# Other order and smaller pieces for the first late weight slabs of a decoder-layer kernel

## The chip, the cores and the metric

The kernel runs as one program on all 8 cores of a Trainium2 chip. Its time is the device time of the slowest core, in microseconds; a trace of one execution, taken on the slowest core (core 3), goes with it, and the other seven cores are recorded too. TensorE, VectorE (DVE), ScalarE (ACT), GpSimd (POOL) and SyncE (SP) each run a program of their own and wait for one another on semaphores. SyncE issues all loads and stores here, in the order of its program: a wait in it holds up everything behind it.

## What is computed

One inference step of one decoder layer, for a prompt of 512 tokens and 8 single-token samples, model width 1024. A combined projection feeds eight heads of dilated window attention and eight heads of a delta-rule state (RWKV-7); their outputs meet in an output projection, a layer norm, a gated convolutional FFN and a second layer norm.

```python
h, k_new, v_new, wkv_T = token_mixer(x, x_prev_row, k_cache, v_cache, wkv0, w_in, ...)
x1 = layer_norm(ALPHA * x + h, ln1_g, ln1_b)
f, conv_T = conv_ffn(x1, conv_prev, w_ffn_in, conv_w, conv_b, w_ffn_out)
y = layer_norm(ALPHA * x1 + f, ln2_g, ln2_b)
```

Inside `conv_ffn` one product makes 2 x 2816 columns, and a second one brings 2816 back to 1024. All is float32; where a product runs in the fast format, both factors are split into a high and a low part.

## The kernel before

Each core holds 64 prompt rows of its own and one sample. Its program has four stages. First, the projections: 17 weight tiles `w_raw` of 128 x 1024 floats (512 KB) stream through a ring of three, each issued by `weights` (line 605) when a slot is free; ScalarE makes the high part (line 753), VectorE the low part. Second, the token mixing: two waves of six halving steps, numbered 0 to 11, for the triangular inverse of the delta rule. In each step TensorE turns a matrix, ScalarE copies it to `xx` (line 991), TensorE multiplies (`halving`, `doubling`), VectorE masks and subtracts. Beside the steps run the attention heads (`att_scores`, `att_probs`, `att_values`, the last of which counts `a_pv` to 8) and the sample's path (its scores, its state update on VectorE, its sum `s_sum`). Third, the output projection, group norm and first layer norm. Fourth, the FFN and the second norm.

The weights of the third and fourth stage are 19 slabs of 128 x 4096 floats (2 MB; the last 1 MB): slabs 0 and 1 for the output projection, 2 to 12 for the first FFN product, 13 to 18 for the second. Slab 0 has a place of its own (`first_float`, where the attention's keys and values lay). The others go round a ring of five: `raw` holds three (slabs 1, 2 and 3 first, over the early attention and sample tiles), `raw_late` the next, `raw_last` the fifth. ScalarE makes each slab's high part (`slab_high`, line 1071; slab 0 in four pieces, line 1044), VectorE the low part. Slab 0's high part is made inside the last two halving steps, 10 and 11:

```python
def beside(i):
    ...
    if i in (STEPS - 2, STEPS - 1):
        wait_landed(ac, 0)
        ...
            ins = ac.activation(slab_high_half(0)[:, x], slab_raw(0)[:, x], ACT.Copy)
```

`beside(10)` stands in ScalarE's program ahead of the copies `xx` of step 11, `beside(11)` behind them. Slab 1 is converted after the last wave, slabs 2 and 3 after it, slab 4 after the first norm.

SyncE's program around the change: the sample state is stored (line 658, after `sdec_y`). Then it waits for the eighth attention product (`a_pv`, line 659), the sample's sum and 64 counts of `att_left`, four stores of 16 counts each, that one among them (line 661). Then `slab(0)` to `slab(3)` are issued one behind the other, each as one transfer (line 671); slab 4 when the last halving step is done (`xt_ready`). After `state_ready` and `y_ready` come the residual rows `xo` (line 681), the first norm's two rows `lnp` (line 683), the convolution state `cstate`, and the state's store. From slab 5 on each waits for the slab whose place it takes (`slab_used`). Layer norm 1 (`norm(0, xo)` on VectorE) waits for `xo` and `lnp`.

Of the kernel before, what the change touches and what calls it, by code (L numbers as in the profile page):

```python
# [16 lines left out]
D = 1024  # L17
# [3 lines left out]
H = 8  # L21
# [11 lines left out]
NR = 80  # L33
# [48 lines left out]
SLAB = KT * AW  # L82
# [8 lines left out]
RAW = 3  # L91
RING = RAW + 2
TOK = 3, 4
WARM_START, WARM_LN, WARM_CHAIN = 5, 4, 3
SPLIT_K = 6
LAST = N_LATE - 1


# [44 lines left out]
def layer(nc, a):  # L143
# [5 lines left out]
    def sb(stack, name, shape, dt=F32):  # L149
        return stack.enter_context(nc.sbuf_tensor(name, shape, dt))  # L150
# [126 lines left out]
            first_low = first_slab  # L277
    r2c = ExitStack()
    xo = sb(r2c, "xo", [NR, D])
    z = sb(r2c, "z", [NC, D])  # L280
    x1 = sb(r2c, "x1", [NC, D])
    lnp = sb(r2c, "lnp", [NR, 2, D])
    x1_hi = sb(r2c, "x1_hi", [P, KT, NC], F32R)
    x1_lo = sb(r2c, "x1_lo", [P, KT, NC], F32R)
    cstate = sb(r2c, "cstate", [P, FT, 2])
# [37 lines left out]
    with ExitStack() as later_on:  # L323
        x1_whole = sb(later_on, "x1_whole", [P, KT - SPLIT_K, NC])
    kr = sb(perm, "kr", [P, 2, 4 * OT])
# [14 lines left out]
    def slab_raw(l):  # L340

        return slab_place(l, first_slab, raw, raw_late, raw_last)
# [5 lines left out]
    def slab_high_half(l):  # L348
        return s_hi[:, (l - 1) % HIGH, :] if l else first_high[:, :]

    def wait_landed(engine, l):
        k = (l - 1) % RING if l else RING
        engine.wait_ge(slab_landed[k], 16 * ((l - 1) // RING + 1) if l else 16)

    def split_size(l):

        return SPLIT_K * AW if L_FF <= l < L_DOWN else slab_size(l)

# [83 lines left out]
    a_pv = sem("a_pv")  # L442
# [3 lines left out]
    slab_landed = [sem(f"slab_landed{k}") for k in range(RING + 1)]  # L446
    y_ready = sem("y_ready")
    xo_landed = sem("xo_landed")
    ln1_landed = sem("ln1_landed")
# [110 lines left out]
    sc_ps = sem("sc_ps")  # L560
# [39 lines left out]
    def _(sp):  # L600
# [55 lines left out]

        sp.wait_ge(sdec_y, 1)
        sp.dma_start(a["swkv_out"], swk[:, :, :]).then_inc(att_left, 16)
        sp.wait_ge(a_pv, H)
        sp.wait_ge(s_sum, 1)  # L660
        sp.wait_ge(att_left, 64)

        def slab(l):
            n = slab_size(l)
            if l == RING:

                sp.wait_ge(slab_used, 1)
            if l > RING:

                sp.wait_ge(slab_used, l - RING + 1)  # L670
            sp.dma_start(slab_raw(l)[:, 0:n], a["late"][l, :, 0:n]).then_inc(slab_landed[(l - 1) % RING if l else RING], 16)

        for l in range(RAW + 1):
            slab(l)

        sp.wait_ge(xt_ready, 2 * STEPS)
        slab(RAW + 1)

        sp.wait_ge(state_ready, NB)
        sp.wait_ge(y_ready, 1)  # L680
        sp.dma_start(xo[:, :], a["xo"]).then_inc(xo_landed, 16)
        for k, n in enumerate(("ln1_g", "ln1_b")):
            sp.dma_start(lnp[:, k, :], a[n].broadcast_to([NR, D])).then_inc(ln1_landed, 16)
        sp.dma_start(cstate[:, :, :], a["cstate"]).then_inc(xo_landed, 16)
        for p in range(2):
            sp.dma_start(a["wkv_out"][rows(p)], s0[rows(p), :, rows(p)]).then_inc(outs, 16)
# [9 lines left out]
        for k in range(2):  # L696
            x = slice(AW * k, AW * k + AW)
# [48 lines left out]
    def _(ac):  # L746
# [354 lines left out]
        for k in range(2):  # L1101
# [3 lines left out]
            own(x1_split)  # L1105
        ac.activation(x1_whole[:, :, :], banks[:, 5, (SPLIT_K - 4) * NC:4 * NC].rearrange("p (c t) -> p c t", c=KT - SPLIT_K),
                      ACT.Copy).then_inc(x1_split, 1)
# [593 lines left out]
    def _(pe):  # L1701
# [589 lines left out]
        def whole_product(l, k, first, last):  # L2291

            return mm(banks[0:NC, (l - L_FF) % 2, :], x1_whole[:, k - SPLIT_K, :], slab_raw(l)[:, k * AW:k * AW + AW], first, last)

        def ff_product(i):
# [4 lines left out]
            if i == 0:  # L2300

                for g in range(2):
                    pe.wait_ge(x1_split, g + 1)
                    for k in range(KT // 2 * g, min(KT // 2 * g + KT // 2, SPLIT_K)):
                        mm(banks[0:NC, 0, :], x1_hi[:, k, :], slab_high_half(L_FF)[:, k * AW:k * AW + AW], k == 0, False)
                pe.wait_ge(x1_split, 3)
                for k in range(SPLIT_K, KT):
                    whole_product(L_FF, k, False, False)
# [152 lines left out]
```

## Time and profile before

| what | us |
|---|---|
| median of two runs | 405.0 |
| the two runs | 401.19 and 408.81 |
| the profiled execution, its own time | 401.54 |
| its span on core 3, first to last instruction | 399.8 |
| spans of the eight cores | 393.9 to 399.8 |

The profiled execution's 401.54 us are the span and 1.7 us around it. Times in the rows below count from the start of the span of the core they belong to. Times in brackets are the idle time of the engine just ahead of an instruction, with what ended it; "issue" means that the profile shows nothing it waited for. In the windows, PEclk is the TensorE clock that was granted: 1.00 is 2.4 GHz, 0.50 is 1.2 GHz.

### The profile page before, as it was taken

Reading aid. Unit: us, or ns where it says so; the run is one execution under the profiler, and the core shown is the slowest. Engines: PE = TensorE matmul, PEld = TensorE weight load, DVE = VectorE, ACT = ScalarE, POOL = GpSimd, SP = SyncE. Lnnn points to the kernel's source line nnn. Section 1 sums busy time; section 2 is a strip of 40 time slices with the busy share of each in tenths; the row PEclk is TensorE's granted clock in tenths of the full one; section 3 lists DMA queues with packets and bytes.
Section 4 is the critical chain, followed back from the end, with each engine's and each line's share of the span. In section 5 each row is a group of like instructions: output and inputs, shape, how many; then the busy total and the mean of one; then the engine's idle time right before and its main releaser. Section 6 shows DMA issues by size and latency. Waiting matters only on the chain.

```text
span 399.8 us, 9124 instructions; the slowest of 8 cores (393.9 to 399.8 us)
## 1 busy us (share of the span) xinstructions
PE 378.8 (95%) x3906; PEld 297.6 (74%) x3906; DVE 281.7 (70%) x480; ACT 196.1 (49%) x261; POOL 19.8 (5%) x23
## 2 busy tenths in 40 slices
PE   7899999999999998999999999899999999999993
PEld 2799999999999987677689788798545555556550
DVE  1766973798976272587556566487889999989934
ACT  3566554356345246333534321277457657577701
POOL 0000000000000303010000000000100000000400
PEclk9999999999999999999999999699999999999997
DMA  7773342362120051010000005997958999999300
GB/s 203 262 241 130 106 151 73 122 201 103 52 107 2 28 151 29 17 30 17 15 16 2 16 4 202 318 346 231 283 211 255 381 344 341 330 343 339 158 2 27
DMA packets 11141, 61.82 MB, mean 155 GB/s; under 512 B 2774, under 2 KB 3186, under 8 KB 8156
## 3 DMA queue, kind: packets, MB, share of 16 engines
q1 hardware_dynamic: 11100, 61.23, 45.9%
q8 instruction: 31, 0.51, 0.5%
q14 instruction: 10, 0.08, 0.1%
HBM read 60.37 MB, written 0.85 MB: 153 GB/s over the span
## 4 chain that ended last, share of the span: by engine, by line
PE 70%; DVE 11%; DMA 7%; ACT 7%; issue 2%; SPq 1%; ACTq 0%; DVEq 0%
PE banks L1703 66%; DMA raw<-in_late 3%; DMA x_raw<-in_x 3%; DVE slab_lows L1157 2%; ACT s_hi L1071 2%; PE banks L1955 1%; DMA w_raw<-in_w 1%; DVE last_low L1157 1%; DVE late_low L1157 1%; ACT xx L991 1%; PE banks L2025 1%; PE banks L1916 1%; ACT hu L1088 1%; DVE conv L1160 1%; DVE own_lo L1157 1%
## 5 line engine op out<-in xcount | busy, mean ns | idle before, releaser
L1703 PE MATMUL banks<-x_hi,w_hi 128*128 128x258 f32 x272 | 76.6, 289 | 1.8 <-ACT x_hi L844 1.8
L1703 PE MATMUL banks<-x_lo,w_hi 128*128 128x258 f32 x272 | 76.8, 284 | 1.4 <-DVE x_lo L1157 1.4
L1703 PE MATMUL banks<-x_hi,w_lo 128*128 128x258 f32 x272 | 76.7, 284 | 0.0
L1703 PEld LDWEIGHTS banks<-x_hi,w_hi 128*128 128x128 f32 x272 | 50.7, 189 | 4.5 <-issue 3.4
L1703 PEld LDWEIGHTS banks<-x_lo,w_hi 128*128 128x128 f32 x272 | 51.5, 189 | 2.1 <-DVE x_lo L1157 1.3
L1703 PEld LDWEIGHTS banks<-x_hi,w_lo 128*128 128x128 f32 x272 | 51.4, 189 | 0.0
L1157 DVE TENSOR_TENSOR slab_lows<-raw,s_hi 128x3072 fp32r<-128x3072 f32 (+1 forms) x11 | 41.1, 3744 | 2.2 <-ACT s_hi L1071 2.0
L753 ACT ACTIVATE w_hi<-w_raw 128x1024 fp32r<-128x1024 f32 x17 | 18.0, 1061 | 37.4 <-DMA w_raw<-in_w 37.4
L1071 ACT ACTIVATE s_hi<-raw 128x3072 fp32r<-128x3072 f32 (+1 forms) x11 | 33.8, 3081 | 0.9 <-DMA raw<-in_late 0.6
L1157 DVE TENSOR_TENSOR w_lo<-w_raw,w_hi 128x1024 fp32r<-128x1024 f32 x17 | 20.8, 1225 | 12.2 <-ACT w_hi L753 11.8
L1703 PE MATMUL banks<-s_hi,x_hi 128*67 128x512 f32 x66 | 28.8, 449 | 0.0
L1703 PE MATMUL banks<-s_hi,x_lo 128*67 128x512 f32 x66 | 25.4, 397 | 0.0
L991 ACT ACTIVATE xx<-banks 128x256 f32<-128x256 f32 (+1 forms) x24 | 9.7, 403 | 21.6 <-PE banks L1955 20.9
L1115 ACT ACTIVATE hu<-banks,par 67x512 f32<-67x512 f32 x11 | 7.5, 683 | 19.4 <-PE banks L1703 18.4
L1703 PE MATMUL banks<-xx,at 64*64 64x64 f32 x640 | 12.1, 222 | 4.9 <-ACT xx L991 2.6
L1703 PE MATMUL banks<-s_hi,h_hi 128*67 128x512 f32 x40 | 15.8, 396 | 0.8 <-ACT s_hi L1071 0.8
L1703 PEld LDWEIGHTS banks<-xx,at 64*64 64x64 f32 x640 | 10.5, 135 | 7.4 <-ACT xx L991 5.5
L1703 PEld LDWEIGHTS banks<-xt,pc_even 64*64 64x64 f32 x384 | 13.2, 149 | 3.4 <-issue 2.4
L1703 PE MATMUL banks<-slab_lows,x_hi 128*67 128x512 f32 x42 | 15.7, 394 | 0.0
L1703 PE MATMUL banks<-s_hi,h_lo 128*67 128x512 f32 x40 | 15.7, 393 | 0.0
L1703 PEld LDWEIGHTS banks<-s_hi,x_hi 128*67 128x67 f32 x66 | 9.0, 138 | 8.5 <-issue 2.3
L1703 PEld LDWEIGHTS banks<-s_hi,x_lo 128*67 128x67 f32 x66 | 9.1, 138 | 8.2 <-issue 3.2
(356 smaller groups left out, 793.2 us busy)
## 6 DMA issues: line engine op xcount, KB each, us to landing
raw<-in_late SPq DMA_DIRECT2D x11, 2048.0 KB, 12.6
w_raw<-in_w SPq DMA_DIRECT2D x17, 512.0 KB, 4.2
raw_late<-in_late SPq DMA_DIRECT2D x3, 2048.0 KB, 12.1
raw_last<-in_late SPq DMA_DIRECT2D x3, 2048.0 KB, 12.5
own_raw<-in_w_qr SPq DMA_DIRECT2D x3, 1024.0 KB, 6.2
x_raw<-in_x SPq DMA_DIRECT2D x4, 516.0 KB, 9.7
first_float<-in_late SPq DMA_DIRECT2D x1, 2048.0 KB, 11.0
abias<-in_abias SPq DMA_DIRECT2D x8, 132.0 KB
```

The source lines that it names most:

```text
L753: ac.activation(w_hi[:, s % W_RING, :], w_raw[:, s % W_RING, :], ACT.Copy).then_inc(w_hi_ready, 1)
L991: ac.activation(out, made, ACT.Copy).then_inc(x_ready, 1)
L1071: ac.activation(slab_high_half(l)[:, 0:n], slab_raw(l)[:, 0:n], ACT.Copy).then_inc(slab_hi, 1)
L1088: ac.activation(zq[:, :], z[:, :], ACT.Square, bias=lst[:, 1:2], accum_out=lst[:, 2:3]).then_inc(sqrt_done, 1)
L1115: ac.activation(hu[:, i % 2, :], banks[0:NC, i % 2, :], ACT.Copy, scale=par[0:NC, COL["halo"]:COL["halo"] + 1])\
L1157: return ve.tensor_tensor(out, a0, a1, op)
L1160: return ve.scalar_tensor_tensor(out, a0, s, a1, op0, op1)
L1703: return pe.matmul(out, l, r, start=start, stop=stop)
L1916: ins = pe.transpose(banks[:, tok_bank(n, i), quarter(c)], x[:, c, token(n)], ident)
L1955: ins = pe.transpose(banks[:, 2 * k + i // 2, (i % 2) * P:(i % 2) * P + P], xt[:, k, quarter(i)], ident)
L2025: ins = pe.transpose(banks[:, 5, n * OT:(n + 1) * OT], probs[:, h % 2, token(n)], ident[0:OT, 0:OT])
```

## The change

Slabs 2 and 3 are issued first, ahead of the wait for `a_pv`: slab 2 when the sample's sum and the four stores are done, slab 3 when slab 2 has landed. Then come the wait for `a_pv`, slab 0 as one transfer, and slab 1 when slab 0 has landed. Slabs 1, 2 and 3 go in four quarters of 128 x 1024 floats, and each quarter but the first waits until the one ahead of it has landed. (In the kernel's numbers from 0 these are slabs 1 to 3, the second to the fourth.) The residual rows and the first norm's rows are issued when the keys' last product is done (`sc_ps`), ahead of slab 4; `lnp` changes places with `z` and `x1` in memory, so that what now lands early lies over keys and values that are done with. A quarter counts 16 on its slab's semaphore, so a whole slab counts 64 in the first turn, and `landed` says from which count a slab is there.

```diff
--- before.py
+++ after.py
@@ -93,6 +93,7 @@
 TOK = 3, 4
 WARM_START, WARM_LN, WARM_CHAIN = 5, 4, 3
 SPLIT_K = 6
+PIECES = 4
 LAST = N_LATE - 1
 
 
@@ -277,9 +278,9 @@
             first_low = first_slab
     r2c = ExitStack()
     xo = sb(r2c, "xo", [NR, D])
+    lnp = sb(r2c, "lnp", [NR, 2, D])
     z = sb(r2c, "z", [NC, D])
     x1 = sb(r2c, "x1", [NC, D])
-    lnp = sb(r2c, "lnp", [NR, 2, D])
     x1_hi = sb(r2c, "x1_hi", [P, KT, NC], F32R)
     x1_lo = sb(r2c, "x1_lo", [P, KT, NC], F32R)
     cstate = sb(r2c, "cstate", [P, FT, 2])
@@ -348,9 +349,11 @@
     def slab_high_half(l):
         return s_hi[:, (l - 1) % HIGH, :] if l else first_high[:, :]
 
+    def landed(l):
+        return 16 * ((l - 1) // RING + 1 + (PIECES - 1) * ((l - 1) % RING < RAW)) if l else 16
+
     def wait_landed(engine, l):
-        k = (l - 1) % RING if l else RING
-        engine.wait_ge(slab_landed[k], 16 * ((l - 1) // RING + 1) if l else 16)
+        engine.wait_ge(slab_landed[(l - 1) % RING if l else RING], landed(l))
 
     def split_size(l):
 
@@ -656,7 +659,6 @@
 
         sp.wait_ge(sdec_y, 1)
         sp.dma_start(a["swkv_out"], swk[:, :, :]).then_inc(att_left, 16)
-        sp.wait_ge(a_pv, H)
         sp.wait_ge(s_sum, 1)
         sp.wait_ge(att_left, 64)
 
@@ -670,17 +672,32 @@
                 sp.wait_ge(slab_used, l - RING + 1)
             sp.dma_start(slab_raw(l)[:, 0:n], a["late"][l, :, 0:n]).then_inc(slab_landed[(l - 1) % RING if l else RING], 16)
 
-        for l in range(RAW + 1):
-            slab(l)
-
-        sp.wait_ge(xt_ready, 2 * STEPS)
-        slab(RAW + 1)
-
-        sp.wait_ge(state_ready, NB)
-        sp.wait_ge(y_ready, 1)
+        def slab_paced(l):
+
+            for q in range(PIECES):
+                if q:
+                    sp.wait_ge(slab_landed[l - 1], 16 * q)
+                x = slice(SLAB // PIECES * q, SLAB // PIECES * (q + 1))
+                sp.dma_start(slab_raw(l)[:, x], a["late"][l, :, x]).then_inc(slab_landed[l - 1], 16)
+
+        slab_paced(2)
+        sp.wait_ge(slab_landed[1], 16 * PIECES)
+        slab_paced(RAW)
+        sp.wait_ge(a_pv, H)
+        slab(0)
+        sp.wait_ge(slab_landed[RING], 16)
+        slab_paced(1)
+
+        sp.wait_ge(sc_ps, 1)
         sp.dma_start(xo[:, :], a["xo"]).then_inc(xo_landed, 16)
         for k, n in enumerate(("ln1_g", "ln1_b")):
             sp.dma_start(lnp[:, k, :], a[n].broadcast_to([NR, D])).then_inc(ln1_landed, 16)
+
+        sp.wait_ge(xt_ready, 2 * STEPS)
+        slab(RAW + 1)
+
+        sp.wait_ge(state_ready, NB)
+        sp.wait_ge(y_ready, 1)
         sp.dma_start(cstate[:, :, :], a["cstate"]).then_inc(xo_landed, 16)
         for p in range(2):
             sp.dma_start(a["wkv_out"][rows(p)], s0[rows(p), :, rows(p)]).then_inc(outs, 16)
```

On SyncE, before, from the store of the sample state to slab 4 and the convolution state (`raw` is slabs 1, 2, 3 in turn, `first_float` slab 0, `raw_late` slab 4):

```order
L658 DMA swkv_out<-swk 128x256 [waits sdec_y]
L671 DMA first_float<-in_late 128x4096 [waits att_left,s_sum,a_pv]
L671 DMA raw<-in_late 128x4096 x3
L671 DMA raw_late<-in_late 128x4096 [waits xt_ready]
L681 DMA xo<-in_xo 80x1024 [waits y_ready,state_ready]
L683 DMA lnp<-in_ln_g 80x1024
L683 DMA lnp<-in_ln_b 80x1024
L684 DMA cstate<-in_cstate 128x44
```

Here slab 0 leads, with slabs 1 to 3 right behind it and no wait between. And on SyncE in the changed kernel, over the same stretch (`slab_landed5` is slab 0's semaphore, `slab_landed0`, `1` and `2` those of slabs 1, 2 and 3):

```order
L661 DMA swkv_out<-swk 128x256 [waits sdec_y]
L681 DMA raw<-in_late 128x1024 [waits att_left,s_sum]
L681 DMA raw<-in_late 128x1024 [waits slab_landed1] x4
L681 DMA raw<-in_late 128x1024 [waits slab_landed2] x3
L673 DMA first_float<-in_late 128x4096 [waits a_pv]
L681 DMA raw<-in_late 128x1024 [waits slab_landed5]
L681 DMA raw<-in_late 128x1024 [waits slab_landed0] x3
L692 DMA xo<-in_xo 80x1024 [waits sc_ps]
L694 DMA lnp<-in_ln_g 80x1024
L694 DMA lnp<-in_ln_b 80x1024
L673 DMA raw_late<-in_late 128x4096 [waits xt_ready]
L701 DMA cstate<-in_cstate 128x44 [waits y_ready,state_ready]
```

Slab 0, which led, now stands behind eight quarters, seven of which wait for a landing; slab 1 has moved behind slab 0's landing, and `xo` and `lnp` have moved ahead of slab 4.

On ScalarE, around the first two pieces of slab 0, before (`first_high` is slab 0's high part; the first two rows are the copies of halving step 10, the last two those of step 11):

```order
L991 ACTIVATE xx<-banks 128x8x32 [waits t_ps,amix_hi]
L991 ACTIVATE xx<-banks 128x8x32 [waits t_ps,x_ready]
L1044 ACTIVATE first_high<-first_float 128x1024 [waits state_ready,slab_landed5,x_ready]
L1044 ACTIVATE first_high<-first_float 128x1024
L991 ACTIVATE xx<-banks 128x4x64 [waits t_ps]
L991 ACTIVATE xx<-banks 128x4x64 [waits t_ps,x_ready]
```

The pieces stand between the two steps' copies. And on ScalarE in the changed kernel, where these rows stand as they did, at lines 17 higher:

```order
L1008 ACTIVATE xx<-banks 128x8x32 [waits t_ps,amix_hi]
L1008 ACTIVATE xx<-banks 128x8x32 [waits t_ps,x_ready]
L1061 ACTIVATE first_high<-first_float 128x1024 [waits state_ready,slab_landed5,x_ready]
L1061 ACTIVATE first_high<-first_float 128x1024
L1008 ACTIVATE xx<-banks 128x4x64 [waits t_ps]
L1008 ACTIVATE xx<-banks 128x4x64 [waits t_ps,x_ready]
```

Nothing moved there: both `xx` copies of step 11 stay behind the pieces that wait for slab 0.

## Rows read from the trace of the kernel before

**Rows 1.** Spans and granted clock of cores 1, 3 and 6.
```profile
core 1: 398.8 us, clock 0.991
...
core 3: 399.8 us, clock 0.986
...
core 6: 393.9 us, clock 0.994
```
**Rows 2.** Chain that ended last, core 3: start us, us, what.
```profile
250.16 1.73 issue
251.89 7.56 PE banks L1703 x91
...
260.36 13.49 PE banks L1703 x168
...
335.79 13.30 DMA raw<-in_late
```
**Rows 3.** Windows, core 3: length, busy PE PEld DVE ACT POOL, PEclk, DMA, GB/s.
```profile
252.00:253.00 1.00, 1.00 (x11) 0.93 (x12) 0.42 (x1) 0.32 (x1) 0.00 (x0) 0.61 0.98 344
...
259.00:260.00 1.00, 1.00 (x11) 1.00 (x10) 0.51 (x1) 0.08 (x1) 0.00 (x0) 0.97 0.91 344
...
396.00:400.00 4.00, 0.00 (x0) 0.00 (x0) 1.12 (x2) 0.00 (x0) 0.00 (x0) 0.50 0.22 67
```
**Rows 4.** Windows, core 1, around the same place, same columns.
```profile
248.00:252.00 4.00, 1.73 (x67) 1.35 (x66) 3.20 (x7) 0.77 (x2) 0.00 (x0) 1.00 0.95 324
252.00:256.00 4.00, 3.85 (x87) 3.64 (x87) 2.03 (x5) 2.00 (x2) 0.00 (x0) 1.00 0.98 344
```
**Rows 5.** Timeline of core 3, ScalarE: start us, us, line, op, tiles [idle before].
```profile
252.68 2.01 ACT L1044 ACTIVATE first_high<-first_float 128x1024 fp32r<-128x1024 f32 x2 [3.29 <-DMA first_float<-in_late]
...
259.92 0.88 ACT L991 ACTIVATE xx<-banks 128x256 f32<-128x256 f32 x2 [5.24 <-PE banks L1955]
...
272.02 3.62 ACT L1071 ACTIVATE s_hi<-raw 128x4096 fp32r<-128x4096 f32 x1
...
293.74 2.76 ACT L1071 ACTIVATE s_hi<-raw_late 128x3072 fp32r<-128x3072 f32 x1
```
**Rows 6.** Timeline of core 3, SyncE's issues.
```profile
228.54 0.37 SPq L658 DMA_DIRECT2D swkv_out<-swk  x1
241.65 0.35 SPq L671 DMA_DIRECT2D first_float<-in_late  x1
...
265.60 0.33 SPq L671 DMA_DIRECT2D raw_late<-in_late  x1
```
**Rows 7.** SyncE's waits, core 3, 225 to 290 us: total, times, longest us.
```profile
SPq L671 <- PE banks L1703: 19.0, 3, 11.3
...
SPq L661 <- DMA swkv_out<-swk: 1.4, 1, 1.4
```
**Rows 8.** Timeline of core 3: a weight tile's issue and its first use.
```profile
99.54 0.33 SPq L605 DMA_DIRECT2D w_raw<-in_w  x1
...
103.66 1.06 ACT L753 ACTIVATE w_hi<-w_raw 128x1024 fp32r<-128x1024 f32 x1 [3.46 <-DMA w_raw<-in_w]
```
**Rows 9.** Timeline of core 6: the same.
```profile
109.28 0.33 SPq L605 DMA_DIRECT2D w_raw<-in_w  x1
...
112.56 1.06 ACT L753 ACTIVATE w_hi<-w_raw 128x1024 fp32r<-128x1024 f32 x1 [2.61 <-DMA w_raw<-in_w]
```
**Rows 10.** DMA issues of core 3: count, KB each, median us to landing.
```profile
w_raw<-in_w SPq DMA_DIRECT2D x17, 512.0 KB, 4.2
raw_late<-in_late SPq DMA_DIRECT2D x3, 2048.0 KB, 12.1
...
first_float<-in_late SPq DMA_DIRECT2D x1, 2048.0 KB, 11.0
...
kv<-srow SPq DMA_DIRECT2D x4, 0.5 KB, 2.7
```
**Rows 11.** Slab 0 on core 6, from issue to landing.
```profile
DMA to landing us min/median/max: 8.6/8.6/8.6
```

More of the change, by code:

```diff
@@ L671, in slab @@
             sp.dma_start(slab_raw(l)[:, 0:n], a["late"][l, :, 0:n]).then_inc(slab_landed[(l - 1) % RING if l else RING], 16)
-        for l in range(RAW + 1):
-            slab(l)
+        def slab_paced(l):
[12 more added lines that the diff above has]
+        sp.wait_ge(sc_ps, 1)
+        sp.dma_start(xo[:, :], a["xo"]).then_inc(xo_landed, 16)
+        for k, n in enumerate(("ln1_g", "ln1_b")):
+            sp.dma_start(lnp[:, k, :], a[n].broadcast_to([NR, D])).then_inc(ln1_landed, 16)
         sp.wait_ge(xt_ready, 2 * STEPS)
@@ L680, in _ @@
         sp.wait_ge(y_ready, 1)
-        sp.dma_start(xo[:, :], a["xo"]).then_inc(xo_landed, 16)
-        for k, n in enumerate(("ln1_g", "ln1_b")):
-            sp.dma_start(lnp[:, k, :], a[n].broadcast_to([NR, D])).then_inc(ln1_landed, 16)
         sp.dma_start(cstate[:, :, :], a["cstate"]).then_inc(xo_landed, 16)
```

## The prediction, made before the changed kernel was timed

> **What bounds the kernel now.** I read the cores first. The eight spans lie between 393.9 and 399.8 us, and core 3, which is profiled, is the slowest and has the lowest mean clock, 0.986 against 0.994 on core 6 [rows 1]. Second, the chain that ended last on core 3: over this stretch it runs through TensorE, and at 250 us it breaks. TensorE stands still for 1.73 us with nothing named as the releaser ("issue"), and the next 91 matmuls take 7.56 us [rows 2]. Third, one-microsecond windows over that stretch: the granted clock is at 0.61 in the microsecond from 252 and back at 0.97 in that from 259 [rows 3]. So the array ran at the lower level (1.2 GHz, 0.50) from about 252.4 to 259.0, 6.6 us, which costs 3.3 us of work at 2.4 GHz. On core 1 the clock stayed at 1.00 in the same place [rows 4]. All this happens while the slabs flow in. Fourth, ScalarE, which converts them: its first conversion of slab 0 started at 252.68 and had waited 3.29 us for that slab's transfer, and the next two copies `xx`, for which TensorE waits, stand behind it in ScalarE's program and ran at 259.92 [rows 5]. That makes slab 0 the one slab with a deadline in the middle of the chain. It was met: ScalarE was free again at 254.7 and then waited 5.24 us for TensorE.
>
> **The change part by part.** Only SyncE's program is rewritten: no instruction of the four computing engines is added, removed or moved, and the conversions still want slab 0 first, then 1, 2 and 3.
>
> *Slabs 2 and 3 first, in quarters.* They no longer wait for the last attention product (`a_pv`), only for the sample path. When is that on core 3? The store of the sample state was issued at 228.54 for 0.37 us [rows 6], and SyncE then waited 1.4 us for it to land and 11.3 us more for the product [rows 7]: 228.54 + 0.37 + 1.4 = 230.3, and 230.3 + 11.3 gives the 241.6 at which slab 0 went out. So slab 2 starts 11.3 us earlier than anything before. But each quarter waits until the previous one has landed, and slab 0 stands behind all eight in the same queue. A quarter is 128 x 1024 floats, 512 KB, the very shape of a `w_raw` load. One of these alone in flight on core 3 was issued at 99.54 and used at 103.66, 4.12 us later [rows 8], and their median to landing is 4.2 us [rows 10]. On core 6 it was 109.28 to 112.56, 3.28 us [rows 9]. I take 4.15 us from issue to issue, as core 3 is the slowest, with ends 3.3 and 4.4. Seven such steps (slab 3's last quarter isn't waited for) and 0.4 us for the last issue: 230.3 + 29.0 + 0.4 = 259.7 for the issue of slab 0, where it was 241.65 [rows 6].
>
> *Landing of slab 0.* It took 11.0 us on core 3 with three slabs behind it [rows 10], and 8.6 us on core 6 [rows 11]. Now half a megabyte lies ahead of it and nothing behind. I take 10 us, with ends 8.6 and 12.5: landed at 269.7. The first conversion takes 2.01 us [rows 5], so the two `xx` copies start at 271.8 instead of 259.92: **+11.9 us**. What waits behind the conversion is ScalarE's queue, and TensorE waits for that; TensorE, DVE and the rest of the chain up to the output hang on these copies.
>
> A rule of the Trainium skill bears on the quarters: its page "DMA: Bandwidth & Descriptors", section "Anatomy of one DMA — SWDGE (gpsimd) path", fits a transfer as some 2.0 us fixed plus the bytes at 436 GB/s. It speaks against eight serial quarters, as each pays the fixed part, yet by it a quarter would take 3.2 us and slab 0 6.8 us, and my estimate by that page would be 406.6 us. Core 3's rows are longer on both counts, 4.12 and 11.0 us, and the sum goes by them.
>
> *The stall and the clock.* With one quarter in flight, I expect the 1.73 us gap to go; whether or not, it is now in the shade, since TensorE arrives early and waits for `xx` until 271.8. Without the gap (1.73) and the slow stretch (3.3) it would have wanted `xx` at about 254.9, so it idles for some 17 us. After an idle of 1.73 us the clock fell for 6.6 us [rows 2, 3], and at the end of the program, with TensorE idle, it stands at 0.50 [rows 3]. I expect the same 6.6 us at half speed once it resumes: 3.3 us lost, of which about four fifths on the chain, as 13.49 us from 260.36 on are TensorE's [rows 2]: **+2.6 us**, with ends 0 (core 1 kept its clock after a gap) and 3.3.
>
> *Slab 1 after slab 0, in quarters.* It lands at 269.7 + 4 x 4.15 = 286.3. ScalarE converted it at 272.02 [rows 5], which moves to 272.02 + 11.9 + 2.6 = 286.5: covered, **0 us**. If the clock doesn't fall, ScalarE would be there at 283.9 and wait 2.4 us instead, so this and the clock stand in for each other rather than add.
>
> *Residual and norm rows earlier.* The residual and the first norm's rows go out before slab 4 instead of after `y_ready`. Neither appears on the chain, and the output norm's load has its old place: **0 us**. What they are moved past is slab 4, now queued behind slab 1's last quarter (269.7 + 12.45 + 0.4 = 282.5) and three loads of some 0.4 us, so issued at 283.8. The transforms that release it (265.60 before [rows 6]) are ready at 280.1, 3.7 us sooner. It lands by 283.8 + 12.1 = 295.9 [rows 10], and its conversion at 293.74 [rows 5] moves to 308: covered. The swap of two tiles in memory costs nothing; it lets these rows land where the keys are done with.
>
> *After that.* The last broken place of the chain is a transfer of 13.30 us from 335.79 [rows 2], issued when TensorE frees a slab, so it moves along with the rest; I see nothing that gives time back. **Sum: 11.9 + 2.6 = 14.5 us on 401.54 of the profiled execution (span 399.8 and 1.7 around it): 416.0 us.** The two runs shown have a median of 405.0, with 401.19 the lower; I count from the profiled one.
>
> **The rivals.**
>
> *Quarters flow as on core 6 (chance 0.13).* With 3.28 us and 0.05 between, and 8.6 us for slab 0: 230.3 + 23.3 + 0.4 + 8.6 = 262.6, `xx` at 264.7, +4.8 and +2.6 for the clock: 408.9 us. For it: core 6 had these numbers, and with less in flight on all cores core 3 may get there. Against it: core 3's 4.12 us was measured with one load in flight too [rows 8]. The rule of the page above falls in this case.
>
> *Not slower: pacing removes the stall and slab 0 is in time (0.03).* TensorE's gap and slow clock at 250 us go, 1.73 + 3.3 = 5.0 us, and the time is 396.5 us. It decides at one point, the step of a quarter: slab 0 must have landed by 252.8, so be issued by 244.2, which leaves (244.2 - 230.7) / 7 = 1.9 us for each. A time equal to that of before, with `xx` at 259.9 and the clock at full speed, needs (249.2 - 230.7) / 7 = 2.6 us. But even a row of 0.5 KB takes 2.7 us to land [rows 10], so this is nearly excluded.
>
> *Everything at the long end (0.09).* A step of 4.4 us, 12.5 us for slab 0: `xx` at 276.1, +16.2, with the full 3.3 us of clock: 421.0 us, and 423 if slab 1 is late as well. For it: the slowest of eight cores sets the time, and all of them load at once.
>
> **How the numbers follow.** The main case has 0.74, around 416 and itself between 410 and 421; a hundredth is left for what no case sees. The range 407 to 423 takes in the first and the last rival and leaves out the second. A difference of 2%, about what a measurement here can tell from none, is 8.0 us, so 409.6 and above is slower. The long end and the main case lie above, the latter but for its lower edge (0.02); the first rival ends at 408.9, just under the line, and three quarters of it count as within, as does the not-slower rival. Slower 0.84, within 2% 0.15, faster 0.01.
>
> **What would show it.** Right, if on the slowest core the eight quarters are issued about 4 us apart from 230 on, slab 0 near 260; if ScalarE's first conversion of slab 0 has an idle time of some 20 us before it, put down to that transfer; if TensorE is idle from about 255 to 272 and the granted clock is 0.50 for some microseconds after; and if from there on every piece of the chain has its old length, only later. The step is wrong if the quarters come 3.3 us apart or less; the landing is wrong if slab 0 takes 8 us or 12; the clock term is wrong if the windows behind the idle show 1.00, or if slab 1's conversion waits. The whole is wrong if slab 0 lands before ScalarE asks for it, or if the layers behind the first norm run shorter than before.

## The result, and the profile after

The changed kernel takes 420.03 us, the kernel before, on the same chip, 401.23 us: a ratio of 1.0473, 95% interval [1.0439, 1.0507]. It is slower by 4.7%. Some executions here run in a slower state with a lower clock on one die, and the ratios in this document are taken over the others alone, so they differ a little from the quotient of two medians. The profiled execution took 419.8 us, with a span of 418.0 us. The forecast was 416.0 us, in a range of 407 to 423.

Spans and clocks of three of the eight cores; core 2 is now the slowest and is the one profiled. Every core is longer than before, core 3 the least, by 9.3 us [rows 1], and every mean clock is lower.

```profile
core 0: 414.7 us, clock 0.962
...
core 2: 418.0 us, clock 0.968
...
core 4: 408.1 us, clock 0.980
```

The chain on core 2 between 229 and 300 us (start us, us, what). In the kernel before TensorE filled this stretch, with a gap of 1.73 us [rows 2]; now it is a row of transfers.

```profile
231.06 3.98 DMA raw<-in_late
...
235.06 3.60 DMA raw<-in_late
...
255.08 3.59 DMA raw<-in_late
...
259.05 9.61 DMA first_float<-in_late
...
268.68 4.38 DMA raw<-in_late
...
273.07 4.77 DMA raw<-in_late
...
277.86 6.04 DMA raw<-in_late
...
283.92 5.76 DMA raw<-in_late
...
289.78 3.62 ACT s_hi L1088
```

Read it from the top. Seven steps of a quarter each lead from 231.06 to the issue of slab 0 at 259.05; slab 0 takes 9.61 us; then four more quarters bring slab 1, and only then does ScalarE convert it. Where slab 0 was issued at 241.65 on core 3 before [rows 6], it is now 17 us later.

ScalarE's timeline on core 2 shows the two places at which this reaches an engine: 18.56 us of waiting for slab 0, where it was 3.29 us [rows 5], and 5.41 us for slab 1, where there was none.

```profile
268.73 2.00 ACT L1061 ACTIVATE first_high<-first_float 128x1024 fp32r<-128x1024 f32 x2 [18.56 <-DMA first_float<-in_late]
270.64 0.78 ACT L1008 ACTIVATE xx<-banks 128x256 f32<-128x256 f32 x2
...
289.78 3.62 ACT L1088 ACTIVATE s_hi<-raw 128x4096 fp32r<-128x4096 f32 x1 [5.41 <-DMA raw<-in_late]
```

Windows of two microseconds on core 2 (length, busy PE, PEld, DVE, ACT, POOL, granted clock, DMA share, GB/s): TensorE has stood still since 256.6 and does so until 271.06, the granted clock goes to 0.50 (1.2 GHz) while it stands, and is back at 1.00 (2.4 GHz) only near 275, some 4 us after the work resumes at 271. Behind the wait for slab 1 the same thing happens again: 0.50 from 292 on, back at 1.00 from 300.

```profile
258.00:260.00 2.00, 0.00 (x0) 0.00 (x0) 0.00 (x0) 0.00 (x0) 0.00 (x0) 1.00 0.13 20
...
272.00:274.00 2.00, 2.00 (x25) 1.88 (x22) 1.39 (x2) 1.95 (x4) 0.00 (x0) 0.50 0.14 53
274.00:276.00 2.00, 2.00 (x21) 1.88 (x21) 0.00 (x0) 1.97 (x3) 0.00 (x0) 0.79 0.79 162
276.00:278.00 2.00, 2.00 (x30) 1.93 (x27) 1.41 (x3) 0.05 (x1) 0.00 (x0) 1.00 0.26 100
...
294.00:296.00 2.00, 2.00 (x5) 1.16 (x6) 0.54 (x2) 0.88 (x2) 0.00 (x0) 0.50 1.09 467
...
298.00:300.00 2.00, 2.00 (x8) 1.12 (x8) 1.92 (x4) 2.00 (x2) 0.00 (x0) 0.81 0.03 6
```

One thing did improve. Between 226 and 257 us TensorE had gaps without a releaser on every core before, 0.4 to 2.3 us in all; in the changed kernel none of the eight cores has one. The gain is in the shade of the wait for slab 0.

So on the slowest cores, core 2 against core 3 of before, the span grew by 18.2 us: 10.7 to the `xx` copies (270.64 against 259.92 [rows 5]), 1.7 from there to the cast of `nu` at the lower clock, 4.3 in which TensorE stands for slab 1's conversion, and 1.5 left over. The matmul groups behind the second wait, from 294.41 to 301.22, took 6.81 us where the same groups took 4.79 on core 3 before, 2.0 more at the lower clock; 0.5 of that was got back further on. On any one core the first term differs, as core 3 had been the latest: core 2 itself went from 254.80 to 270.64, core 3 from 259.92 to 267.52. TensorE's line behind slab 1 on core 2, with the 4.3 us:

```profile
293.73 1.26 PE L1720 MATMUL banks<-jtmp,cst 128*128 128x268 f32 x2 [4.32 <-ACT jtmp L1095]
```

### The profile page after: what moved, and what is told of

Read it like the earlier page. It is cut to its first block, busy times and chain, and to the rows that moved or that the text cites. A ratio compares the mean times of both kernels' runs of the same rounds, so it can differ in the third digit from the quotient of the medians.

```text
span 418.0 us, 9133 instructions; the slowest of 8 cores (408.1 to 418.0 us)
## 1 busy us (share of the span) xinstructions
PE 380.8 (91%) x3906; PEld 298.1 (71%) x3906; DVE 281.4 (67%) x480; ACT 195.9 (47%) x261; POOL 20.3 (5%) x23
## 4 chain that ended last, share of the span: by engine, by line
PE 62%; DMA 18%; DVE 9%; ACT 8%; issue 1%; SPq 1%; ACTq 0%; DVEq 0%
PE banks L1720 59%; DMA raw<-in_late 12%; DMA w_raw<-in_w 4%; ACT s_hi L1088 3%; DMA first_float<-in_late 2%; DVE slab_lows L1174 1%; DVE late_low L1174 1%; DVE last_low L1174 1%; PE banks L1933 1%; ACT xx L1008 1%; ACT hu L1105 1%; DVE w_lo L1174 1%; DVE conv L1177 1%; DVE own_lo L1174 1%; SPq L612 1%
## 5 line engine op out<-in xcount | busy, mean ns | idle before, releaser
L1174 DVE TENSOR_TENSOR w_lo<-w_raw,w_hi 128x1024 fp32r<-128x1024 f32 x17 | 20.8, 1225 | 11.9 <-ACT w_hi L770 11.5
L1720 PE MATMUL banks<-s_hi,x_lo 128*67 128x512 f32 x66 | 25.3, 396 | 0.0
L1720 PE MATMUL banks<-xx,off 64*64 64x64 f32 x64 | 3.1, 268 | 14.6 <-ACT xx L1008 14.5
L1720 PEld LDWEIGHTS banks<-xt,pc_even 64*64 64x64 f32 x384 | 12.8, 146 | 4.4 <-issue 2.8
L790 ACT ACTIVATE pre<-banks 128x516 f32<-128x516 f32 x13 | 7.8, 603 | 15.8 <-PE banks L1720 15.6
## 6 DMA issues: line engine op xcount, KB each, us to landing
raw<-in_late SPq DMA_DIRECT2D x8, 2048.0 KB, 11.6
raw_late<-in_late SPq DMA_DIRECT2D x3, 2048.0 KB, 11.4
raw_last<-in_late SPq DMA_DIRECT2D x3, 2048.0 KB, 11.9
```

Of the source, the lines that this page charges most:

```text
L790: ac.activation(halves(out), banks[:, b:b + 2, 0:XH], ACT.Copy).then_inc(in_copied, 1)
L1174: return ve.tensor_tensor(out, a0, a1, op)
L1720: return pe.matmul(out, l, r, start=start, stop=stop)
```

## The experiments

The questions were four. Is it the place behind paced quarters that makes slab 0 late, or their number and size? What does the fallen clock cost? Why is slab 1 late on some cores? And can the gap-free stretch be had without the price?

### What the pacing costs: whole, halves, eighths

One number is changed, 4 pieces to 1, 2 or 8; the order stays.

```
-PIECES = 4
+PIECES = 1      # e2; 2 in e8, 8 in e9
```

Whole slabs: 

> The changed kernel with slabs 1, 2 and 3 each as one transfer instead of four quarters (the order, and the wait for the slab ahead, stay). Theory (it is the eight serial landings ahead of slab 0, not the order as such): slab 2 lands at about 240, slab 3 is issued there, slab 0 goes out behind the attention product at 241.6 and lands behind slab 3 at 252 to 256, so xx starts at 255 to 258 and the time is 397 to 404 us. Rival (the order alone: two slabs ahead of slab 0 cost their full transfer): slab 0 lands at 260 or later, 408 us or more. If whole slabs bring TensorE's stall back at an earlier place, an idle of 1 to 2 us without a releaser shows between 232 and 250.

Halves: 

> The changed kernel with halves (1 MB) instead of quarters. Theory (slab 0 waits for the serial landings ahead of it): three steps of 6.1 us (the median landing of the 1 MB loads) instead of seven of 3.95, so slab 0 is issued at 231 + 18.3 + 0.4 = 249.7, lands at 259.3, xx at 261.3, some 9 us earlier than with quarters; slab 1 lands in time: 404 to 409 us. Rival (any pacing of these slabs costs the same): 418 us or more.

Eighths: 

> The changed kernel with eighths (256 KB) instead of quarters. Theory: fifteen steps of about 3.15 us (a 256 KB load lands in 3.1 us), so slab 0 is issued at 231 + 47.3 + 0.4 = 278.7 and lands at 288.3; xx at 290.3, 19.7 us later than with quarters; slab 1 lands 25 us behind slab 0 where ScalarE wants it after some 16, 9 us more; 440 to 450 us. Rival (the bytes ahead of slab 0 count, not the number of landings): no later than with quarters, 417 to 423 us.

| pieces | time us | ratio to before, 95% interval | slab 0 issued, eight cores |
|---|---|---|---|
| 1 | 403.74 | 1.0091 [1.0051, 1.0131] | 240.0 to 243.0 |
| 2 | 411.0 | 1.0254 [1.0216, 1.0292] | 244.6 to 247.0 |
| 4 | 420.03 | 1.0473 [1.0439, 1.0507] | 255.9 to 259.1 |
| 8 | 441.33 | 1.1018 [1.0988, 1.1049] | 270.9 to 274.2 |

The time rises with the number of waits. SyncE's timeline in the kernel with eighths, core 0 (start, us, issues): the sixteen issues span 42.47 us, less 0.33 us for the last issue that is 15 steps of 2.81 us.

```profile
231.68 42.47 SPq L681 DMA_DIRECT2D raw<-in_late  x16
274.19 0.43 SPq L673 DMA_DIRECT2D first_float<-in_late  x1
```

By the same count, averaged over eight cores, a 256 KB step took 2.81 us, a 512 KB step 3.83, a 1 MB step 5.37. A line through the first two leaves 1.8 us that do not depend on the bytes, one through the last two 2.3 us. The Trainium skill, page "DMA: Bandwidth & Descriptors", section "Anatomy of one DMA — SWDGE (gpsimd) path", puts that fixed part at about 2.0 us for another issuing path; the fixed part agrees with these rows, as 2.0 lies between the two, and its 436 GB/s does not: from 256 to 512 KB a step grows by 1.02 us (257 GB/s), from 512 KB to 1 MB by 1.54 us (341 GB/s), here with eight cores loading. Of the 21.3 us between four and eight pieces, slab 0's later issue gives some 15; slab 1 goes in eight steps too, and ScalarE waits 3.7 to 11.4 us for it.

With whole slabs the expected time was met, and the TensorE gaps were back (1.8 to 3.3 us on each core), though slab 0 went out as early as before. It was not what held `xx`, which ran at 255.9 to 260.9 us: slab 0 was there at 251.7 to 258.5, and TensorE waited for `xx` on core 6 alone, for 0.43 us. The gaps moved it, and the lower clock behind them on six cores. With two, four or eight pieces no core has such a gap. The chain of that kernel on core 0:

```profile
239.21 0.83 issue
...
250.79 2.19 issue
252.97 7.45 PE banks L1720 x91
```

With halves slab 0 went out sooner than expected and was there at 255.7 to 260.4 us, where 259.3 had been forecast, but the time was 2 us over the forecast: on cores 1 and 4 the clock stayed low for longer than I had counted, and from `xx` to `nu` they took 14.73 us.

### The other edit alone

The kernel before, with only the earlier loads of the residual and the norm rows and the swapped tiles:

```
+        sp.wait_ge(sc_ps, 1)
+        sp.dma_start(xo[:, :], a["xo"]).then_inc(xo_landed, 16)
...
         sp.wait_ge(xt_ready, 2 * STEPS)
         slab(RAW + 1)
```

> The kernel before with the residual rows, the first norm's two rows and their places in memory as in the changed kernel, and nothing else of the change. Theory: no effect, within 2 us of the kernel before (399 to 403 us), since they neither stood on the chain nor push slab 4 into it. Rival B: they cost several us, 405 us or more.

Measured 400.43 us, ratio 0.9990 [0.9965, 1.0015]: no effect, as both the prediction and this expectation said. The whole loss is the slabs' new order and pacing.

### Slab 3 behind slab 0 and slab 1

```
-        sp.wait_ge(slab_landed[1], 16 * PIECES)
-        slab_paced(RAW)
         sp.wait_ge(a_pv, H)
         slab(0)
         sp.wait_ge(slab_landed[RING], 16)
         slab_paced(1)
+        sp.wait_ge(slab_landed[0], 16 * PIECES)
+        slab_paced(RAW)
```

> The changed kernel with one thing undone: slab 3's four quarters stand behind slabs 0 and 1, so only slab 2's four stand ahead of slab 0. Theory (slab 0's place in the queue is the cost): slab 0 is issued three quarter steps after 231, 231 + 3 x 3.95 + 0.4 = 243.3, lands 9.6 us later at about 253, as in the kernel before (252.65), and TensorE's 14 us of waiting for xx go. Slab 3 comes late instead (four quarters behind slab 1, about 289, where ScalarE wants it at about 281), which costs up to 3 us: 398 to 405 us. Rival A (quarters that wait for one another cost wherever they stand): it stays at 412 or more. Rival B (the earlier residual and norm rows cost): no change, 420.

Measured 415.39 us, ratio 1.0353 [1.0295, 1.0410]: a miss for the main case; the time lies in the range of rival A. Slab 0 was issued at 243.58 on core 0 and `xx` ran at 253.6 to 260.4 us on all cores, so the lateness of slab 0 was gone, and still only a quarter of the loss came back. SyncE's timeline on core 0, then the chain there, show where it went:

```profile
255.47 27.57 SPq L681 DMA_DIRECT2D raw<-in_late  x8
283.09 0.42 SPq L692 DMA_DIRECT2D xo<-in_xo  x1
```

```profile
286.10 13.22 DMA cstate<-in_cstate
...
299.34 0.68 DVE z L1629
```

Eight paced quarters held SyncE for 27.57 us, and all that stands behind them in its program went out late. `cstate` is a load of 22 KB; behind slab 4 in the DMA queue it took 13.22 us, and DVE's normalization waited for it, on all eight cores, for 8.3 to 12.8 us. ScalarE also waited 4.4 to 8.5 us for slab 3. The wait had moved, not gone. On four cores gaps of 1.4 to 2.6 us in TensorE were back, while slab 0 was in flight whole; the low clock of core 0 lies in the shade of its wait for `cstate`.

### Slab 1 without pacing

```
-        sp.wait_ge(slab_landed[RING], 16)
-        slab_paced(1)
+        for q in range(PIECES):
+            x = slice(SLAB // PIECES * q, SLAB // PIECES * (q + 1))
+            sp.dma_start(slab_raw(1)[:, x], a["late"][1, :, x]).then_inc(slab_landed[0], 16)
```

> The changed kernel with slab 1's four quarters issued right behind slab 0, with no wait between. Theory (slab 1's pacing is a second, smaller cost, and was 5.4 us of ScalarE's waiting on the slowest core): slab 1 lands at about 276, ScalarE no longer waits for it, the second fall of the clock behind that wait goes too, and the time is 413 to 416 us; slab 0's lateness and TensorE's idle of 14 us stay. Rival (slab 1 was hidden, as predicted, and only slab 0 and the clock count): no change, 418 to 421 us.

Measured 421.52 us, ratio 1.0511 [1.0452, 1.0571]: a miss in the time. On no core did ScalarE wait for slab 1 any more, so that part held. But two of the slow cores, 0 and 4, now got slab 0 later; the third, core 6 (420.5 us), had slab 0 in flight for 12.4 us and the clock low for long behind it (14.73 us from `xx` to `nu`). Core 0, SyncE's issues and ScalarE's first conversion:

```profile
233.21 32.94 SPq L681 DMA_DIRECT2D raw<-in_late  x8
266.19 0.43 SPq L673 DMA_DIRECT2D first_float<-in_late  x1
```

```profile
277.09 2.00 ACT L1062 ACTIVATE first_high<-first_float 128x1024 fp32r<-128x1024 f32 x2 [27.13 <-DMA first_float<-in_late]
```

Seven steps took 32.6 us there, against 25.3 to 27.6 in the changed kernel. It had started late, and its first step was long too (5.68 us); the last two, from 254.99 on, took 5.00 and 5.80 us, when six other cores sent slabs 0 and 1 behind each other (from 254.8 to 260.0 on, each core counted from its own start; that all start together is assumed). The same is seen in the changed kernel itself, on core 1, in the four quarters of slab 1:

```profile
267.99 3.31 DMA raw<-in_late
...
275.42 3.51 DMA raw<-in_late
...
278.95 5.94 DMA raw<-in_late
```

Six other cores issued a whole slab of 2 MB (slab 4) between 278.6 and 281.3 us. The quarter in flight then took 5.94 us on core 1, 6.28 on core 5, 6.04 and 5.76 on core 2, after 3.3 to 4.8 before. On cores 1 and 5, and in core 2's last quarter, the core's own residual rows, norm rows and slab 4 stood in the queue too; behind core 2's quarter of 6.04 us nothing of its own did. So I put the long quarters down to the neighbours' whole slabs. That is read from things that happen at the same time; no run isolates it. The Trainium skill, page "HBM Reference", section "Specifications (TRN2)", says that two cores of a pair share their memory's bandwidth, about 716 GB/s; that another core's transfers can stretch a quarter agrees with these rows. No run here had a core loading alone, so how much each neighbour adds wasn't measured.

### The clock

Extra matmuls of constants fill TensorE's wait for `xx` in step 11, 24 of them first:

```
                 if i == STEPS - 1:
                     pe.wait_ge(amix_lo, 1)
+                    keep_clock(24, cst[:, 0:512])      # 13 in the second run
```

> The changed kernel with 24 matmuls of 128x512 (0.449 us each, 10.8 us) written to an unused bank by TensorE while it waits for the copies xx of step 11; they change no result. They end before the copies come on all eight cores by the changed kernel's trace (idle of 14.5 us on core 2). Theory (the idle costs a second sum through the clock, 1.7 us on core 2 and up to 5.7 us on core 0 between xx and the copy nu, and more behind the wait for slab 1): the granted clock stays at 1.00 behind the wait, the way from xx to nu is 7.6 us on every core as before instead of 9.2 to 13.3, and the time is 415 to 418 us. Slab 1's wait gets longer where it was hidden. Rival (the clock costs nothing, as slab 1 is late anyway): 419 to 421 us.

Measured 420.39 us, ratio 1.0490 [1.0458, 1.0523]: inconclusive in the time, as the dose was wrong. Such a matmul leaves two records of 0.43 to 0.45 us, and the expectation counted one; the 24 lasted 20.77 us instead of 10.8, and TensorE came to `xx` 3.8 to 6.5 us after ScalarE had begun the copies. The clock, though, was held: 0.993 to 0.998 on every core, and from the first matmul on `xx` to the first on `nu` it took 8.02 us on all eight. (In the kernel before, ScalarE's way from `xx` to `nu`, expected as 7.6 us everywhere, took that on cores 3 and 4 alone and 8.2 to 9.0 us on the others, as a gap of 0.4 to 1.2 us without a releaser lay in it.) The second run has 13:

> The kernel after, with 13 extra matmuls of constants on TensorE while it waits for the xx copies of step 11. In the run with 24 of them each cost 0.865 us, so 13 take some 11.2 us and end before xx is there on every core; the dose is now right. Theory (half the clock behind the wait costs 2 to 6 us a core): granted clock near 1.00 behind the wait, from xx to the cast nu 7.6 us on every core instead of 9.2 on core 2 and 13.3 on core 0; but on core 2, the slowest, the first half of that is taken back by slab 1, which lands at 289.7 all the same, so the whole is 415 to 418 us against 420.0. Rival (the clock is a record without a price, or slab 1 takes all of it back): xx to nu stays above 9 us on core 0, or the time stays at 419 to 421.

Measured 420.66 us, ratio 1.0444 [1.0370, 1.0517]: the time is the rival's. The rows give the price all the same, since the filler ended just before `xx` on some cores and too early on others. TensorE's timeline on core 0, where it had stood for 5.66 us, and on core 5, where it had stood for 0.82 us:

```profile
272.16 1.97 PE L1720 MATMUL banks<-xx,off 64*64 64x64 f32 x32 [5.66 <-ACT xx L1008]
...
286.89 1.80 PE L1720 MATMUL banks<-nu,btok_later 128*128 128x128 f32 x8
```

```profile
266.42 1.15 PE L1720 MATMUL banks<-xx,off 64*64 64x64 f32 x32 [0.82 <-ACT xx L1008]
...
274.43 1.16 PE L1720 MATMUL banks<-nu,btok_later 128*128 128x128 f32 x8
```

The same work takes 8.01 us on core 5 and on core 7 (8.02), which kept 2.4 GHz; 14.73 us on cores 0 and 2; 9.57 to 10.06 us on the rest. In the changed kernel core 0 is at 14.73 and the other seven at 9.56 to 10.35. A lost clock therefore costs 1.5 to 2.3 us here or 6.7 us, with nothing in between. The whole time did not show it, because slab 0 landed at other moments in that execution (`xx` at 266.0 to 273.3 us) and slab 1 was waited for on five cores; what the clock alone would give back in the whole time stays open.

### Looking for a version that beats both

Four kernels keep slab 0 early in different ways. First slab 2 in quarters, then slab 0 in quarters with ScalarE's first conversion waiting for two of them, then slabs 1 and 3 whole and without waits:

```
-        sp.wait_ge(slab_landed[1], 16 * PIECES)
-        slab_paced(RAW)
         sp.wait_ge(a_pv, H)
-        slab(0)
-        sp.wait_ge(slab_landed[RING], 16)
-        slab_paced(1)
+        slab_paced(0)
+        slab(1)
+        slab(RAW)
...
-                wait_landed(ac, 0)
+                ac.wait_ge(slab_landed[RING], 32 * (i % 2 + 1))
```

The counts in `landed` and the semaphore in `slab_paced` are fitted to this; that is left out here.

> Another order with what the pacing is good for: slab 2 in quarters from 231, then, behind the attention product, slab 0 in quarters too, ScalarE's first conversion waiting for two of its quarters and the second for all four; then slabs 1 and 3 whole with no wait between, and the rows. Theory (pacing removes TensorE's stall, which was 0.4 to 2.3 us on every core before and 0 on all cores after; only slab 0's place behind other slabs was wrong): two quarters of slab 0 have landed at 251 to 253, xx starts at 253 to 256, TensorE doesn't stall before that and the clock stays at 1.00: 394 to 398 us, 1 to 1.5% faster than the kernel before. Rival (the stall comes back in another place, or the paced slab 0 is late): 400 us or more.

Measured 405.91 us, ratio 1.0111 [1.0073, 1.0150]: a miss. Cores 0, 4, 5 and 6 came to 392.9 to 395.1 us without a gap in TensorE, as hoped, but core 7 ended at 406.7 us. Its slab 2 had started at 233.30, and its slab 0 needed 14.94 us for four issues:

```profile
247.00 14.94 SPq L682 DMA_DIRECT2D first_float<-in_late  x4
261.99 0.90 SPq L673 DMA_DIRECT2D raw<-in_late  x2
```

The first half was nearly in time: `xx` on core 7 ran at 257.89, 1.8 us later than on that core before. The second half was not. The fourth quarter landed at 266.9, and ScalarE's second conversion had to wait for it; the copy of `nu` stands behind that conversion, so TensorE stood for 3.17 us until 269.57, and the granted clock was 0.50 in the windows from 270 to 282 and back at 1.00 in that from 284. The rival, paced slab 0 late, is what happened on this core. The profile names no releaser for either wait; the program has the one on slab 0's second half and the other on `nu`. ScalarE's:

```profile
266.98 2.00 ACT L1060 ACTIVATE first_high<-first_float 128x1024 fp32r<-128x1024 f32 x2 [5.70 <-issue]
```

Next only slab 2 in quarters ahead, then slabs 0, 1 and 3 whole and without waits:

```
         slab_paced(2)
-        sp.wait_ge(slab_landed[1], 16 * PIECES)
-        slab_paced(RAW)
         sp.wait_ge(a_pv, H)
         slab(0)
-        sp.wait_ge(slab_landed[RING], 16)
-        slab_paced(1)
+        slab(1)
+        slab(RAW)
```

Here too `landed` is fitted, which is left out.

> The kernel after, cut down to slab 2 alone in paced quarters when the sample path is done; then slabs 0, 1 and 3 whole and without waits. Theory (each paced quarter ahead of slab 0 costs its 4 us step, and nothing else of the change costs): three steps of 3.6 to 4 us end at 242 to 243, as early as the product that slab 0 waits for, so slab 0 is issued at 242 to 243.5 and lands at 252 to 254, xx within 2 us of before; 399 to 404 us. Rival (slab 0, once out, is stretched by the other cores as it was in the kernel after): slab 0 lands behind 256 on some core, 405 us or more.

Measured 404.31 us, ratio 1.0052 [1.0014, 1.0089], 0.3 us past the theory's end. Slab 0 was there at 251.5 to 255.3 us, so the rival's 256 wasn't reached; gaps of 0.2 to 2.6 us are back on six cores once slabs 0, 1 and 3 stand in the queue together.

Then the kernel before with one wait added, so that slab 0 travels alone:

```
-        for l in range(RAW + 1):
+        slab(0)
+        wait_landed(sp, 0)
+        for l in range(1, RAW + 1):
             slab(l)
```

> The kernel before, with one wait added: slabs 1 to 3 are issued when slab 0 has landed. Theory (what delays slab 0 and stalls TensorE in the kernel before is the three slabs queued behind it): slab 0 lands in 8 to 9 us instead of 8.6 to 11.0, stalls without a releaser before 252 shrink, slab 3 lands near 278 and is just in time; 397 to 401 us, ratio 0.99 to 1.00. Rival (the stall comes with any slab traffic, the own or another core's): the stall only moves to behind 250 us, or slab 3 is late; ratio 1.00 to 1.02.

Measured 403.32 us, ratio 1.0046 [1.0014, 1.0078]: the rival's range. Slab 0, with nothing behind it, still took 8.4 to 10.7 us on the eight cores (10.4 on core 7), where it had taken 8.5 to 11.6 with three slabs behind it, so those add little to it. The gaps did shrink, to none on four cores and 0.3 to 1.5 us on the others. What was lost is again the small load behind the slabs, which held the norm on six cores for 2.1 to 5.6 us; the chain and DVE's timeline of core 7:

```profile
274.17 13.03 DMA cstate<-in_cstate
```

```profile
287.22 0.69 DVE L1614 SCALAR_TENSOR_TENSOR z<-xo,banks 67x512 f32<-67x512 f32 x1 [5.58 <-DMA cstate<-in_cstate]
```

Last whole slabs one at a time, in the order 2, 0, 1, 3:

```
-PIECES = 4
+PIECES = 1
...
         slab_paced(2)
-        sp.wait_ge(slab_landed[1], 16 * PIECES)
-        slab_paced(RAW)
         sp.wait_ge(a_pv, H)
         slab(0)
         sp.wait_ge(slab_landed[RING], 16)
         slab_paced(1)
+        sp.wait_ge(slab_landed[0], 16 * PIECES)
+        slab_paced(RAW)
```

> Whole slabs, each issued when the one ahead has landed, in the order 2, 0, 1, 3; slab 2 still when the sample path is done, slab 0 when the last attention product is also there. Theory (slab 0's place in the queue is what cost 11 us; how much of a core's own traffic is in flight is what stalls TensorE): slab 2 lands near 241, slab 0 near 251, xx at 254 to 257 as before the change, stalls without a releaser between 0 and 1.5 us, time 396 to 402 us. Rival (each core needs its transfers queued behind each other, since the other cores' traffic stretches each of them): slab 1 or slab 3 lands late, ScalarE waits over 3 us for one of them on the slowest core, time 404 us or more.

Measured 399.78 us, ratio 0.9974 [0.9944, 1.0004]: as expected, and not told apart from the kernel before. It is the best of the variants that start a slab early. Slab 0 is in time, and no later slab is waited for by more than 1.3 us; ScalarE on core 3, the slowest, again runs `xx` when TensorE is ready for it, not when slab 0 is:

```profile
252.79 2.00 ACT L1061 ACTIVATE first_high<-first_float 128x1024 fp32r<-128x1024 f32 x2 [3.02 <-DMA first_float<-in_late]
258.92 0.88 ACT L1008 ACTIVATE xx<-banks 128x256 f32<-128x256 f32 x2 [4.12 <-PE banks L1972]
```

Its chain has the gaps still, 1.36 and 1.91 us on core 3, while cores 1, 2, 4 and 7 show none:

```profile
238.43 1.36 issue
...
250.53 1.91 issue
```

## Why the prediction held, and where a step missed

- **Start and steps.** 230.3 was taken for slab 2's start and 4.15 us for a step; core 2 shows 231.06 and (27.95 - 0.33) / 7 = 3.95 us. Slab 0 went out at 259.05 instead of 259.7. Held on the slowest core. Core 3, from whose rows the sum was built, had steps of (25.60 - 0.33) / 7 = 3.61 us and grew by 9.3 us only; that another core took the long end, so that core 2's rows agree so closely, is partly luck. That the steps are the cause is shown by the runs with 1, 2 and 8 pieces.
- **Slab 0.** 10 us were taken, 9.61 measured; `xx` at 270.64 instead of 271.8. The term of +11.9 us measured +10.7 between the two slowest cores.
- **The gap.** Expected to go, it went, on all cores. It is worth nothing here.
- **The clock.** +2.6 us was forecast, with ends 0 and 3.3. On core 2 it cost 1.7 us behind the first wait, and 2.0, of which 0.5 was got back, behind a second one that was not forecast. The upper end was too low: core 0 lost 6.7 us, as its clock stayed at 1.2 GHz for the whole way from `xx` to `nu`. The step took the recovery from one gap [rows 2, 3] as the recovery from any, though the kernel before already showed others: on core 4 the clock stayed at 0.50 for 3.4 us after a gap of 1.15 us, on core 1 it did not fall after one of 2.33. By the prediction's own rows the low stretch on core 3 was 6.8 us, not 6.6, which changes nothing.
- **Slab 1: the step that failed.** "Covered, 0 us" was wrong on the slowest core: ScalarE waited 5.41 us and TensorE stood for 4.3. Two sizes in it were off. Four quarters took 20.95 us instead of 16.6, because the price of a quarter came from a stretch in which each core moved some 71 to 105 GB/s [rows 8]. That price held for the seven steps of slabs 2 and 3, when all cores were pacing (3.61 to 3.95 us), and for slab 1's first two (4.38, 4.77); it failed for the last two (6.04, 5.76), when other cores sent a whole slab 4, which I take for the cause. And ScalarE was ready at 284.37 instead of 286.5, as `xx` came sooner and the clock recovered sooner. The prediction named only the second (2.4 us of waiting if the clock didn't fall), and by its own sign this wait would have been read as a clock that stayed up. Here the clock fell and slab 1 was late all the same. On cores 0, 3, 6 and 7 slab 1 was covered.
- **Residual and norm rows.** 0 us forecast; 0.9990 [0.9965, 1.0015] alone.
- **The sum.** Too low by 3.8 us against the profiled execution: slab 1's 4.3 and the 1.5 that the second fall of the clock left, less the 1.2 that slab 0 came sooner and the 0.9 by which the first fall was cheaper: 3.7. So the errors cancelled in part, and the closeness of the total is better than that of its terms. The missing part is the mis-sized slab 1.

The rivals that ended lower needed either shorter quarters all along (core 6's 3.28 us [rows 9] was reached in single steps, 3.31 on core 1, never over seven) or a gain from the missing gap that outweighs a late slab 0; no kernel here had either on all eight cores. In the one with slab 0 in quarters, cores 0, 4, 5 and 6 had slab 0 in time and no gap, and ended at 392.9 to 395.1 us, against 393.9 to 398.1 before.

## What to carry to other kernels

A load that waits for the landing of the one ahead pays a fixed time at every step, 1.8 to 2.3 us here, so price a paced sequence as a count of steps, and put the load with a deadline ahead of the steps, not behind them. A queue's order counts for everything behind the wait: when the slabs were reordered, a 22 KB load was the one that ended up holding the chain. And a duration holds only as long as the traffic around it stays alike: 512 KB took 3.6 to 4.0 us a step while all eight cores paced, and 5.8 to 6.3 us when others sent whole slabs.

## What the runs showed that I had not expected

- The fallen clock came back in two ways: work of 8.0 us took 9.4 to 10.6 us on most cores and 14.7 us on others, the latter in six different kernels. I found nothing in the rows that tells beforehand which it will be.
- Gaps of TensorE without a releaser (0.2 to 2.6 us each) came in seven of the fourteen kernels, all with whole slabs in flight in this stretch, even one at a time; the changed kernel has none. The packets of the DMA queues show what TensorE lacks in them. One queue loads pieces of the program, 16 KB each; the page of before has it as

```profile
q8 instruction: 31, 0.51, 0.5%
```

  Between 226 and 275 us there are 57 such gaps above 0.15 us. Three are TensorE's waits for `nu` behind slab 0 in quarters. The other 54 stand at one of four places in TensorE's program that lie 256 of its recorded instructions apart, and each of them ends 1.2 to 1.6 us after a packet of that queue has landed; on core 3 before, a packet landed at 250.41 and the gap ended at 251.89 [rows 2]. In the changed kernel these packets come in time: on core 0 the packet landed at 244.45, and TensorE came to the place at 247.98. So TensorE waited for the next piece of its own program, which was late while whole slabs were in flight. This is read from the timing alone; no run moved these loads.
- A slab of 2 MB was hardly faster with its queue to itself. Over the eight cores slab 0 took 8.4 to 10.7 us alone and 8.4 to 10.7 one at a time, against 8.5 to 11.6 with three slabs behind it in the kernel before; in the changed kernel it took 8.5 to 10.9.
